# State space mixer: the residual's copy, the weights' low parts and the first two tiles of the gated linear are put elsewhere in the order

## The diff under test

The copy of the residual is issued by GpSimd once the first Toeplitz blocks have landed, in place of right after the layer ahead; the second magnitudes are set ahead of the wait for the copy. GpSimd waits for the last chain (`s5_st` at 4) before it goes on to the weights' low parts of the gated linear. ScalarE takes the second turned block out ahead of the second kernels. SyncE reads the fourth inputs ahead of the second Toeplitz blocks, and takes 6 in place of 4 of the last 8 result writes, ScalarE 2. In the gated linear the first two tiles are taken together, by blocks 0 to 3, 4 to 5 and 6 to 7; the loop runs over the rest.

```diff
     def split_tile(p, st, j, bank, srcs, at, width, it=None, tiles=0, ks=range(KB), first=True, last=True,
-                   block=None):
+                   block=None, ends=True):
...
-        mm.then_inc(w_done[slot(st, j)], 1)
+        if ends:
+            mm.then_inc(w_done[slot(st, j)], 1)
...
             def toeplitz(q):
                 s.wait_ge(s5_km, 4 * (q + 1))
-                s.wait_ge(s5_zero, 3 if q == 0 else 5)
+                s.wait_ge(s5_zero, 3 if q == 0 else 6)
...
             inputs_out(3)
             toeplitz(0)
             inputs_in(2)
+            inputs_in(3)
             toeplitz(1)
-            inputs_in(3)
             for q in range(4):
...
-                for t in range(CK if q < 3 else CK // 2):
+                for t in range(CK if q < 3 else 6):
                     S5.result_out(s, q, t)
...
             g.wait_ge(s5_vt, 4)
             phases_in(1)
             wait_done(g, OdOut.done)
-            g.dma_start(spill, HT).then_inc(spilled, 16)
             OdOut.waits(g, "sq_free", 7)
             g.wait_ge(s5p_in, 112)
             magnitudes(0)
+            g.wait_ge(s5_tp, 16 * CK)
+            g.dma_start(spill, HT).then_inc(spilled, 16)
+            g.wait_ge(s5_vt, 8)
+            magnitudes(1)
             g.wait_ge(spilled, 80)
             g.wait_ge(s5_r, 8)
             powers_in(2)
             nc.gpsimd.memset(TP[1], 0.0).then_inc(s5_zero, 1)
-            g.wait_ge(s5_vt, 8)
-            magnitudes(1)
             g.wait_ge(s5_st, 1)
...
             result_in(1)
             result_in(2)
+            g.wait_ge(s5_st, 4)
...
-            v.wait_ge(s5_zero, (4, 6, 7, 8)[q])
+            v.wait_ge(s5_zero, (4, 5, 7, 8)[q])
...
             kernels(0)
-            kernels(1)
             for q in range(3):
                 S5.turned_out(a, q + 1)
+                if q == 0:
+                    kernels(1)
...
-            for t in range(CK // 2, CK):
+            for t in (6, 7):
                 S5.result_out(a, 3, t)
...
         def pe(p):
             st = Glu.st
-            with p.Fori(0, st.tiles // 4) as it:
-                for j in range(4):
+            src = [PTA[:, 0], PTA[:, 1]]
+            for ks in (range(4), range(4, 6), range(6, 8)):
+                for j in range(2):
+                    if ks[0] == 0:
+                        p.wait_ge(evicted[pair(st, j)], (st.n0 + j) // 2 - 1)
+                    split_tile(p, st, j, 2 * Glu.banks(j), src, 0, T, ks=ks, first=(ks[0] == 0), last=(ks[-1] == 7),
+                               block=(lambda k: p.wait_ge(s5_part, k + 1)) if j == 0 else None, ends=(ks[-1] == 7))
+            p.wait_ge(s5_ye, 16)
+            for j in range(2, 4):
+                p.wait_ge(evicted[pair(st, j)], (st.n0 + j) // 2 - 1)
+                split_tile(p, st, j, 2 * Glu.banks(j), src, 0, T)
+            with p.Fori(0, st.tiles // 4 - 1) as it:
+                for j in range(4, 8):
 
                     p.wait_ge(evicted[pair(st, j)], span((st.n0 + j) // 2 - 1, it, 2))
-                    split_tile(p, st, j, 2 * Glu.banks(j), [PTA[:, 0], PTA[:, 1]], 0, T, it, 4,
-                               block=(lambda k: p.wait_ge(s5_part, k + 1)) if j == 0 else
-                               (lambda k: p.wait_ge(s5_ye, 16)) if j == 2 else None)
+                    split_tile(p, st, j, 2 * Glu.banks(j), src, 0, T, it, 4)
```

## The program it belongs to

```python
def s5_mixer(x, a_re, a_im, log_dt, b_re, b_im, c_re, c_im, d_skip, w_glu, w_out):
    u = x.reshape(bsz, seq, SSM_GROUPS, SSM_GROUP)           # 64 groups of 16
    ...                                    # lbar, bb: discretized state matrices, 64 states a group
    bu_re = jnp.einsum('blgh,gph->lbgp', u, bb_re)
    bu_im = jnp.einsum('blgh,gph->lbgp', u, bb_im)
    _, _, s_re, s_im = lax.associative_scan(_ssm_combine, (a_seq_re, a_seq_im, bu_re, bu_im), axis=0)
    y = (jnp.einsum('lbgp,ghp->blgh', s_re, c_re) - jnp.einsum('lbgp,ghp->blgh', s_im, c_im))
    y = y.reshape(bsz, seq, D_MODEL) + d_skip * x
    h = jax.nn.gelu(y)
    val, gate = jnp.split(h @ w_glu, 2, axis=-1)
    z = val * jax.nn.sigmoid(gate)
    return z @ w_out
```

## Where the time went without the edit

| what | value |
|---|---|
| median of 3 runs | 4333.94 us |
| the profiled execution, its own time | 4331.79 us |
| its span | 4329.7 us |
| TensorE (PE) busy, share of the span | 4069.3 us, 94% |
| VectorE, ScalarE, GpSimd busy | 2002.5, 1271.1, 1316.0 us |
| TensorE busy in 1790 to 1812 us, granted clock | 11.13 of 22 us, 0.57 |
| VectorE busy in the same stretch | 21.55 of 22 us |
| TensorE busy in 1862 to 1880 us, in 1880 to 1905 us | 6.22 of 18 us, 19.00 of 25 us |
| TensorE busy in 1905 to 1985 us | 80.0 of 80 us |
| the chains' first steps (L2404) on VectorE begin at | 1789.27, 1811.84, 1833.68, 1855.51 us |
| last step of the last chain (L2427) | 1876.04 us, 3.25 us long |
| ScalarE takes out the second kernels (L2477), after 22.83 us of waiting for the first Toeplitz blocks' DMA | 1800.57 us |
| the taps of the third quarter (L2546) begin | 1819.25 us |

### One profiled run, no edit

One profiled execution on the slowest core, in us unless ns is written; L12 is line 12 of the kernel. 1 busy time (PEld: TensorE's weight loads), 2 busy tenths in 40 slices (PEclk: granted clock), 3 DMA queues, 4 the chain that ended last, 5 costly groups with the idle time before them and its releaser, 6 DMA issues.

```text
span 4329.7 us, 51371 instructions
## 1 busy us (share of the span) xinstructions
PE 4069.3 (94%) x20059; PEld 3112.7 (72%) x20059; DVE 2002.5 (46%) x2420; ACT 1271.1 (29%) x1883; POOL 1316.0 (30%) x791
## 2 busy tenths in 40 slices
PE   7999998899999998889999999999999899999998
PEld 5776774458777774568888888876666578888886
DVE  4264662865676775561443233323444554323322
ACT  3222330212222221231332232234444633223222
POOL 1430000021111111112344444434444444444443
PEclk8999999999999999999999999999999999999999
DMA  6111004331222215741223323322000032333333
GB/s 232 39 39 54 0 0 143 139 134 65 73 79 72 71 60 170 178 134 49 88 93 97 98 97 97 101 79 73 21 25 20 20 112 92 97 97 97 97 100 104
DMA packets 118827, 372.02 MB, mean 86 GB/s; under 512 B 18004, under 2 KB 33679, under 8 KB 114896
## 3 DMA queue, kind: packets, MB, share of 16 engines
q1 hardware_dynamic: 98416, 296.12, 21.7%
q0 software_dynamic: 12784, 59.50, 3.8%
q10 hardware_dynamic: 7472, 14.22, 0.9%
HBM read 329.37 MB, written 38.06 MB: 85 GB/s over the span
## 4 chain that ended last, share of the span: by engine, by line
PE 33%; issue 15%; POOL 6%; DVE 1%; ACT 1%; POOLq 0%; DMA 0%; ACTq 0%; DVEq 0%
PE banks L274 22%; PE banks L3086 6%; POOL w_parts L259 6%; PE banks L3160 2%; PE banks L3189 1%; PE banks L3176 1%; DVE arena L3294 1%; PE banks L3167 0%; ACT arena L3215 0%; PE banks L3362 0%; DVE arena L3279 0%; DVE banks L2756 0%; ACT resid L2730 0%; DVE arena L2752 0%; ACT arena L3235 0%
## 5 line engine op out<-in xcount | busy, mean ns | idle before, releaser
L259 POOL TENSOR_TENSOR w_parts<-w_ring,w_parts 128x1024 fp32r<-128x1024 f32 x344 | 837.7, 2436 | 1101.9 <-ACT w_parts L252 1101.9
L274 PE MATMUL banks<-x_high,w_parts 128*128 128x512 f32 x2944 | 912.1, 390 | 0.0
L252 ACT ACTIVATE w_parts<-w_ring 128x1024 fp32r<-128x1024 f32 x344 | 364.5, 1060 | 1289.4 <-PE banks L274 1280.8
L274 PEld LDWEIGHTS banks<-x_high,w_parts 128*128 128x128 f32 x2944 | 552.6, 188 | 116.9 <-issue 2.1
L274 PE MATMUL banks<-x_low,w_parts 128*128 128x512 f32 x1472 | 572.8, 389 | 0.0
L274 PE MATMUL banks<-hidden_high,w_parts 128*128 128x512 f32 x1600 | 482.2, 391 | 6.0 <-POOL w_parts L259 6.0
L3294 DVE TENSOR_TENSOR_SCAN arena<-arena,flags 128x128 f32<-128x128 f32 (+3 forms) x192 | 229.6, 1200 | 285.7 <-ACT arena L3235 284.3
L274 PEld LDWEIGHTS banks<-hidden_high,w_parts 128*128 128x128 f32 x1600 | 301.9, 189 | 71.0 <-POOL w_parts L259 6.8
L2978 DVE TENSOR_TENSOR hidden_high<-banks,gate_temps 128x512 f32 (+1 forms) x88 | 60.8, 691 | 571.9 <-PE banks L274 571.8
L274 PEld LDWEIGHTS banks<-x_low,w_parts 128*128 128x128 f32 x1472 | 276.3, 188 | 58.9 <-issue 1.9
L1227 PE MATMUL banks<-parts_b,w_ring_low 128*128 128x512 f32 x896 | 303.6, 405 | 14.7 <-DVE resid_low L391 9.7
(11 more groups left out here) (456 smaller groups left out, 6468.5 us busy)
## 6 DMA issues: line engine op xcount, KB each, us to landing
w_ring<-in_weights SPq DMA_DIRECT2D x488, 512.0 KB, 3.5
arena<-in_hy_dft SPq DMA_DIRECT2D x11, 1536.0 KB, 6.1
s_cl<-arena POOLq DMA_DIRECT2D x4, 1152.0 KB, 5.4
resid<-in_xT ACTq DMA_DIRECT2D x2, 2048.0 KB, 25.9
resid<-in_xT POOLq DMA_DIRECT2D x1, 4096.0 KB, 13.6
arena<-in_fn_seq POOLq DMA_DIRECT2D x1, 4096.0 KB, 18.3
resid_spill<-resid POOLq DMA_DIRECT2D x1, 4096.0 KB, 12.6
s_e<-arena POOLq DMA_DIRECT2D x4, 1024.0 KB, 5.1
```

The source lines that it names most:

```text
L252: nc.scalar.activation(WP[:, g % 2, 0, :], WR[:, (g % RING) * TILE:(g % RING + 1) * TILE], ACT.Identity).then_inc(w_hi, 1)
L259: nc.gpsimd.tensor_tensor(WP[:, g % 2, 1, :], WR[:, (g % RING) * TILE:(g % RING + 1) * TILE], WP[:, g % 2, 0, :].bitcast(F32), ALU.subtrac ...
L274: mm = nc.tensor.matmul(PS[:, bank + h // H, :], w[a][:, k % KB, :], srcs[b][:, k, at + h:at + h + H], start=(first and i + q == 0), stop= ...
```

## Forecast, written ahead of the run

The state space stage was taken as bound by VectorE's four back-to-back chains, with TensorE full behind it. The terms 7.8 + 4 + 5 - 1 gave about 16 us less, so 4318 us, range 4309 to 4327.

## Timing with the edit

New time over old: 0.997, so close to no change.

The changed kernel takes 4320.73 us, median of 8 runs (4316.28 to 4326.43), against 4334.65 us before (8 runs, 4327.2 to 4339.7): ratio 0.997, 95% interval 0.9961 to 0.9979. By the interval that is 9 to 17 us less. The profiled execution, the slowest of the 8, took 4326.43 us with a span of 4324.5 us.

A forecast was written before the change was run, and what follows sets the result against it.

The forecast's parts named there:

- The copy behind the Toeplitz blocks: At chain 0's start: without its 11.66 us wait for the inputs' write, it begins about 1781.4 us, gaining 7.8 us.
- the price of the later end: At the read of the third CL block, needed by chain 2's taps: the later-ending copy holds it back, costing 1 us.
- The rival of the forecast: At the taps: they start at 1832.9, chain 2 about 12 us late, pairing gives nothing, 4342 us; chance of slower 0.03.
- The low parts behind the last chain: At the last chain's end: two steps of 3.25 us beside the weights' low parts take 1.23, freeing about 4 us.
- Two tiles taken together: At the first gated tile: the second fills its 2.79 and 3.21 us waits, less about 1 us, leaving 5 us.

## Afterwards

### Why the forecast's time held while its largest term did not

The median fell from 4334.65 to 4320.73 us; 4318 us had been forecast, in a range from 4309 to 4327. The main cause of the gain is the pairing of the first two gated tiles, the second is that the weights' low parts no longer run beside the last chain; the move of the residual's copy gained nothing. The terms are taken by the stage from the first states' matmuls to the end of gated tile 3, which is 162.2 us before and 152.4 us after; the four chains of VectorE steps in it are counted from 0.

**The copy behind the Toeplitz blocks: forecast 7.8 us less 1 us for its later end; measured no gain, perhaps a loss of about 1 us.** The first half was right. Chain 0 no longer waits for the write of the inputs and begins 7.7 us earlier. The step that failed was the price of the later end, put at 1 us on the read of the third CL block, an input of the taps on TensorE. That read did hold TensorE for only 2.0 us. But the same copy also holds the clearing of the second Toeplitz buffer, and so the second Toeplitz blocks' DMA, whose issue took 13.0 us beside the other transfers in place of 7.2; ScalarE waited 13.2 us for it with the third kernels (the taps that it takes out of the banks), and the third turned block stood behind these in its order. So VectorE waited 8.5 us ahead of chain 2, which began 0.8 us later than before. The forecast had followed the path through TensorE and not the one through ScalarE's order. With the copy's order put back alone, the stage took 151.2 us, 1.1 us less than with it moved (such a difference is hardly more than single profiles differ by: chain 0 itself began 0.8 us earlier than before in that run), and the kernel's time could not be told from the changed one (ratios to before 0.9973 and 0.997). With only the third turned block moved ahead of the third kernels, chain 2 began 5.1 us and tile 3 ended 4.9 us earlier, which shows that this order held most of the wait. The 3.25 us that VectorE still waited there came by TensorE, so that path too was worth more than 1 us: TensorE stood 2.98 us for the CL block, and the taps behind it took 9.4 us at a granted clock of 0.50, the lower of the two levels (1.2 GHz), in place of 5.9 us at 1.00 before. In the changed kernel they took 8.5 us at 0.60; there the clock was low already ahead of the CL block (0.61), behind a wait of TensorE of 6.8 us for chain 0. The windows of the taps on TensorE, before, changed, and with the turned block moved (us from and to, length, busy time with the matmuls begun, granted clock, DMA share, GB/s):

```profile
1819.28:1825.15 5.87, 5.87 (x97) 1.00 1.16 215
```

```profile
1817.54:1826.02 8.48, 8.48 (x96) 0.60 1.15 187
```

```profile
1815.93:1825.37 9.44, 9.44 (x96) 0.50 1.17 190
```

The rival of the forecast was a copy that ends late and holds chain 2 by way of the taps. The late chain was right, the path was another: it cost 8.6 us there (the 7.7 us of chain 0 and 0.8 us more), not 12, and did not outweigh the rest. The taps themselves began no later in the stage than before, 34.8 us after its start in place of 41.7, since the first Toeplitz blocks landed 9.0 us after that start in place of 23.0.

**The low parts behind the last chain: forecast 4 us; measured 4.2 us by GpSimd's wait for the last chain alone, in the old order.** The chain's last two steps took 3.25 us each beside the low parts and 1.23 us without. Added alone to the kernel before, the wait ended the last chain and tile 3 about 4.2 us earlier (ratio 0.9986, 0.9977 to 0.9995). In the changed order the wait is nearly idle, 1.8 us: taken out alone, it left the last chain at 19.7 us, since there the low parts start as the chain ends anyway. The stage was then 1.0 us longer, 0.7 us of it ahead of chain 2, where the wait has no part. So in the changed kernel the chain is spared with or without the wait. By the ratios that run was some 6 us slower than the changed kernel (0.9984 against 0.997); the stage does not show this, and it is not explained. What is shown of the mechanism is that these two steps of VectorE slow where they overlap these GpSimd instructions. The Trainium skill, SBUF — State Buffer, section "Who interferes with whom", says that a VectorE instruction with two inputs in SBUF contends with a GpSimd instruction that reads SBUF. The trace agrees: both are of that form, and 1.23 us became 3.25 us.

**Two tiles taken together: forecast 5 us; measured 7.1 us in the gated tiles by the pairing alone, and 6.5 us in the changed kernel.** The mechanism was right and the size too small; left out was the clock behind each wait. Before, TensorE waited 2.79 and 3.21 us inside the first tile, and behind each wait the granted clock was low: 0.63 in the stretch of the next 12 matmuls, which took 4.63 us, and 0.72 in the one behind the second wait. After, the waits are 0.87, 0.26 and 1.03 us and the granted clock is 1.00 in the windows below. These are the windows of the kernel before, on TensorE, and then of the changed one (us from and to, length, busy time with the matmuls begun, granted clock, DMA share, GB/s):

```profile
1885.42:1891.16 5.74, 5.74 (x26) 1.00 0.60 131
1893.95:1898.58 4.63, 4.62 (x12) 0.63 0.62 226
1901.80:1907.00 5.20, 5.20 (x17) 0.72 1.02 419
```

```profile
1887.20:1893.00 5.80, 4.72 (x20) 1.00 0.58 122
1893.05:1911.10 18.05, 18.01 (x78) 1.00 0.79 277
1911.10:1920.00 8.90, 7.91 (x35) 1.00 0.47 184
```

In the middle of the first block 12 matmuls take 4.63 us, 0.39 us each; in the middle of the second 78 take 18.01 us, 0.23 us each. The first 12 of the changed kernel take 3.03 us at a clock of 1.00, so the low clock cost about 1.6 us behind the first wait; behind the second, 17 in 5.20 us in place of some 3.9 are about 1.3 us (estimates from these rows). With the pairing alone on the kernel before, tile 3 ended 47.3 us after the first gated matmul in place of 54.4 (47.9 in the changed kernel), and the kernel's ratio was 0.998 (0.9971 to 0.9989); with all of the change but the pairing it was 56.2 us, and the ratio 0.9993 (0.9984 to 1.0003).

The parts add up in the stage: 7.1 + 4.2 = 11.3 us for pairing and wait, 11.0 us measured with both and the copy in its old place, and 9.9 us with the copy moved as well. The runs give 9 to 17 us for the whole change, so the 4 us between the medians' difference, 13.9 us, and the stage's 9.9 us are within what the runs scatter; they are not explained. That the forecast of 16 us came so close is in part luck. The stage gave only 9.9 us of it: the largest term, 6.8 us with its deduction, was lost, the pairing made up some 2 us, and the medians lie 4 us further apart than the stage shows. The range, 7 to 25 us of gain, was wide enough for 9.9 us as well.

### What to carry to other kernels

Before a transfer is moved back, list everything that waits for its end, and follow each through the order of every engine: a read and a buffer's clearing waited here for one copy, and the loss came by the one that stood ahead of unrelated work on an in-order engine. A wait of TensorE in the middle of dense work can cost more than its length: here the granted clock was 0.63 and 0.72 behind waits of 2.79 and 3.21 us, and stayed at 1.00 with waits of 0.26 to 1.03 us. Interleave a second tile whose operands are there. Work on GpSimd that nobody needs yet is best held back until the limiting VectorE chain is through, which was worth 4.2 us here.

### What was not expected of the hardware

Eight Toeplitz transfers of SyncE took 7.0 us to issue where the DMA engines' busy share was 0.81 (1782.89 us of the changed kernel) and 13.0 us where it was 1.08, beside the read of the CL block and other reads (1811.83 us). Before, the first set took 13.25 us beside the copy, at a share of 1.03, and the second 7.18 us at 0.65. So the long issue moved from one set to the next when the copy was moved; that crowding of the DMA engines is its cause was not tested by itself. And with only GpSimd's wait added to the kernel before, four of the inputs' low parts took 11.73 us beside the weights' low parts, but the gated tiles took 54.4 us as before.
